# Hybrid encoder layer: queries, keys, latents and C values projected already transposed, gates and A values in 512-column chunks

**Trace summary.** How to read it: one execution, slowest core, us unless ns; L and a number is a source line. 1 busy time by engine, 2 the same in 40 slices (tenths; PEclk the granted TensorE clock), 3 DMA queues, 4 the chain that set the end, 5 groups by cost and what they waited for, 6 DMA issues and landing times. The chain is left out here.

```text
span 2296.0 us, 35766 instructions
## 1 busy us (share of the span) xinstructions
PE 1999.7 (87%) x11074; PEld 1753.2 (76%) x11074; DVE 1485.9 (65%) x2398; ACT 1066.5 (46%) x1612; POOL 206.2 (9%) x189
## 2 busy tenths in 40 slices
PE   5999998888888588979998938999609999999997
PEld 4999987787777567768888926888408888888885
DVE  4111135555555378869997635434498999999995
ACT  3111133333333267745555831111107878888884
POOL 2000001111111200000000000000001211111110
PEclk9999999999999889989999969999759999999998
DMA  5222244444443473301112354333329999999993
GB/s 172 96 101 98 74 165 163 162 158 151 158 157 107 146 242 98 94 29 37 37 38 76 106 182 154 120 120 111 142 117 327 392 394 400 395 394 400 394 393 116
DMA packets 170836, 414.01 MB, mean 180 GB/s; under 512 B 16976, under 2 KB 85600, under 8 KB 166272
## 3 DMA queue, kind: packets, MB, share of 16 engines
q1 hardware_dynamic: 137488, 355.33, 42.5%
q10 hardware_dynamic: 27264, 36.70, 4.8%
q0 software_dynamic: 6032, 21.36, 3.7%
HBM read 328.79 MB, written 84.54 MB: 180 GB/s over the span
## 5 line engine op out<-in xcount | busy, mean ns | idle before, releaser
L2089 DVE TENSOR_TENSOR e_lo<-raw,e_hi 128x1024 fp32r<-128x1024 f32 x384 | 468.3, 1279 | 31.2 <-ACT e_hi L2043 29.7
L2043 ACT ACTIVATE e_hi<-raw 128x1024 fp32r<-128x1024 f32 x384 | 388.9, 1065 | 50.2 <-PE Gps L1982 18.2
L684 PE MATMUL PG<-w_hi,hT_hi 128*128 128x372 f32 (+1 forms) x1024 | 349.8, 342 | 13.9 <-DVE hT_lo L486 5.8
L686 PE MATMUL PG<-w_hi,hT_lo 128*128 128x372 f32 (+1 forms) x1024 | 343.3, 335 | 0.0
L685 PE MATMUL PG<-w_lo,hT_hi 128*128 128x372 f32 (+1 forms) x1024 | 343.1, 335 | 0.0
L684 PEld LDWEIGHTS PG<-w_hi,hT_hi 128*128 128x128 f32 x1024 | 193.8, 189 | 18.9 <-issue 13.7
L355 ACT ACTIVATE p_out<-PG 128x372 f32<-128x372 f32 (+1 forms) x128 | 61.8, 483 | 303.8 <-PE PG L686 282.8
L685 PEld LDWEIGHTS PG<-w_lo,hT_hi 128*128 128x128 f32 x1024 | 193.9, 189 | 0.0
L686 PEld LDWEIGHTS PG<-w_hi,hT_lo 128*128 128x128 f32 x1024 | 193.4, 189 | 0.0
L502 DVE CAST w_hi<-w_raw 128x1536 fp32r<-128x1536 f32 x32 | 30.5, 955 | 209.7 <-DMA w_raw<-in_w_in 209.7
L719 PE MATMUL PT<-ident,stage 128*128 128x128 f32 (+1 forms) x592 | 75.0, 278 | 45.7 <-DVE stage L580 35.5
(11 more groups left out here) (274 smaller groups left out, 4218.7 us busy)
## 6 DMA issues: line engine op xcount, KB each, us to landing
raw<-in_w_exp_gate SPq DMA_DIRECT2D x128, 512.0 KB, 6.0
raw<-in_w_exp_up SPq DMA_DIRECT2D x128, 512.0 KB, 7.4
raw<-in_w_exp_down SPq DMA_DIRECT2D x128, 512.0 KB, 6.6
w_raw<-in_w_in SPq DMA_DIRECT2D x32, 768.0 KB, 5.9
s_sig<-p_out SPq DMA_DIRECT2D x64, 192.0 KB, 2.6
msig<-s_sig SPq DMA_DIRECT2D x48, 256.0 KB, 2.9
s_mix<-p_out SPq DMA_DIRECT2D x64, 186.0 KB, 1.9
pin<-s_mix SPq DMA_DIRECT2D x8, 1488.0 KB, 8.8
```

Of the source, the lines that this page charges most:

```text
L684: nc.tensor.matmul(out, hT_hi[:, k, ms], w_hi[par][:, k, 0:W], start=(k == 0), stop=False)
L686: mm = nc.tensor.matmul(out, hT_lo[:, k, ms], w_hi[par][:, k, 0:W], start=False, stop=(k == KT - 1))
L2043: nc.scalar.activation(e_hi[s % SPLIT][:], raw[(KT + SLOTS * j + s) % RAW][:], ACT.Copy).then_inc(S["w_hi"], 1)
L2089: nc.vector.tensor_tensor(e_lo[s % SPLIT][:], raw[at][:], e_hi[s % SPLIT][:].bitcast(F32), ALU.subtract)\
```

**Old kernel.**

- time, median of 3 runs: 2299.84 us (2294.93 to 2300.66)
- the profiled execution, span: 2296.0 us
- TensorE (PE) busy: 1999.7 us (87%)
- VectorE (DVE) busy: 1485.9 us (65%)
- ScalarE (ACT) busy: 1066.5 us (46%)
- GpSimd (POOL) busy: 206.2 us (9%)
- mean granted clock of TensorE: 0.953
- the three projection matmuls (L684 to L686), busy, 1024 each: 349.8, 343.3, 343.1 us
- TensorE transposes in the projection (L719), 592: 75.0 us

**Reference program.**

```python
h = rms_norm(x, norm_mix_g)
proj = h @ w_in                       # (1024, 6048)
qa, ka, va, cq, ckv, kr, qc, kc, vc, gates = split(proj)
# widths  512 512 512 384 256 32 512 128 128 3072
# A: q and k normalised over heads of 64; ALiBi; differential softmax; out rms_norm
# B: q = rms_norm(cq) @ w_uq, heads of 64 + 32 rotary; kv = rms_norm(ckv) @ w_ukv
#    q_rope, kr rotated by position; q and k normalised over 96; softmax
# C: q and k normalised over heads of 64; band of +-128 tokens; sink logit
merged = sum(sigmoid(gate_i) * (o_i @ w_branch_i) for i in (A, B, C))
x = x + merged @ w_o
x = x + expert_choice_ffn(rms_norm(x))   # 16 experts, 128 tokens each, width 1024
```

**Modification.**

`project` is rewritten. The columns of qa, ka, cq, ckv, kr, qc, kc and vc are computed transposed, in 20 blocks of 128 columns by 1024 tokens: the weights are the stationary operand and the input streams, 512 tokens a matmul; kr's 32 columns are repeated four times to fill a block. Ten more blocks follow for the latent up-projections (qr, qn, kn), now split like the rest. Sums of squares over a head are matmuls with a matrix of ones (fp32), rotation is a matmul with a swap matrix, and the inverse root is Ln and Exp with one correction step. High and low parts are stored from the transposed layout, with no TensorE transposes; `mix` and its rereading are gone. The B values, the A values and the gates are then made row by row in chunks of 512 columns. The queries of B are stored without their norm; its inverse is applied in attention as the scale of the exponential. Attention, merge and experts are otherwise as before, save for table loads placed by hand and the sources of the A and C values.

```diff
-N_MIX = COL_GATE
-NCH = 8
-W_MIX = N_MIX // NCH
-W_GATE = 3 * DM // NCH
...
+    blocks = ([("qa", i, COL_QA + P * i) for i in range(4)] + [("ka", i, COL_KA + P * i) for i in range(4)]
+              + [("cq", i, COL_CQ + P * i) for i in range(3)] + [("ckv0", 0, COL_CKV), ("ckv1", 1, COL_CKV + P), ("kr", 0, COL_KR)]
+              + [("qc", i, COL_QC + P * i) for i in range(4)] + [("kc", 0, COL_KC), ("vc", 0, COL_VC)])
+    NI = len(blocks)
+    blocks += [(name, j, None) for name, j in (("qr", 0), ("kn", 0), ("qr", 1), ("kn", 1), ("qn", 0), ("kn", 2), ("qn", 1), ("kn", 3),
+                                               ("qn", 2), ("qn", 3))]
+    NB = len(blocks)
+    kinds = [b[0] for b in blocks]
+    B_CKV1, B_KR, B_CQ2 = kinds.index("ckv1"), kinds.index("kr"), NI - 10
+    NCHUNK, NROW = 7, 8 + 8 * 7
+    NQ = NB + 1 + 4 * NCHUNK
+    HEADS64 = ("qa", "ka", "qc", "kc")
+    NORMED = HEADS64 + ("ckv1", "kn")
+    SUMMED = HEADS64 + ("ckv0", "ckv1", "kn")
+    TURNED = ("kr", "qr")
+    TOKENS = ("cq", "qr", "qn")
+    COPIED = ("kr", "qr", "vc")
...
+        st_hi = [sb(f"st_hi{i}", [P, SEQ]) for i in range(2)]
+        st_lo = [sb(f"st_lo{i}", [P, SEQ]) for i in range(2)]
...
+        PB = [st.enter_context(nc.psum_tensor(f"PB{i}", [P, 1024], F32)) for i in range(3)]
+        SS = st.enter_context(nc.psum_tensor("SS", [P, 1024], F32))
...
             @block.sync
...
+                    for s, buf in enumerate((st_hi[stage_at(b)], st_lo[stage_at(b)])):
...
+                            if name in ("qa", "qc"):
+                                at = 512 * i + 256 * hh + s * P
+                                for d in range(2):
+                                    sp.dma_start(D[name][:, 64 * d:64 * d + 64, at:at + P].rearrange("t p c -> p t c"),
+                                                 src.rearrange("p (t c) -> p t c", t=T)).then_inc(st_out[stage_at(b)], 16)
...
             @block.scalar
...
+                    nc.scalar.activation(sq[b % 2][:], src[:], ACT.Square).then_inc(S["sq"], 1)
...
+                    nc.scalar.activation(r0[:], src[:], ACT.Ln, bias=eps[:], scale=1.0 / W).then_inc(S["ln"], 1)
+                    act.wait_ge(S["ln"], n)
+                    nc.scalar.activation(r0[:], r0[:], ACT.Exp, scale=-0.5).then_inc(S["r0"], 1)
...
+                    nc.scalar.activation(av[:], r0[:], ACT.Square).then_inc(S["asq"], 1)
...
+                for n in range(1, NB + 1):
+                    b = n - 1
+                    if kinds[b] in SUMMED:
+                        square(b)
+                    elif kinds[b] in ("cq", "qn"):
+                        hi(b)
+                        square(b)
+                    else:
+                        copy(b)
...
+                    w_hi(n + 2)
...
+                    if kinds[b] in NORMED:
+                        inverse_root(b)
...
             @block.vector
...
+                def turn(b):
+                    n = nth(TURNED, b)
...
+                    nc.vector.tensor_tensor(dst[:], PB[b % 3][:], cosT[:], ALU.mult).then_inc(S["rx"], 1)
+                    dve.wait_ge(S["perm"], n)
+                    nc.vector.tensor_tensor(sq[b % 2][:], SS[:], sinT[:], ALU.mult).then_inc(S["ru"], 1)
+                    dve.wait_ge(S["ru"], n)
+                    dve.wait_ge(S["rx"], n)
+                    nc.vector.tensor_tensor(dst[:], dst[:], sq[b % 2][:], ALU.add).then_inc(S["rot"], 1)
...
+                def scale(b):
+                    n, W = nth(NORMED, b), width_of(b)
+                    src = SS
+                    if kinds[b] == "kn":
+                        src = vrow
+                        dve.wait_ge(S["sums"], nth(SUMMED, b))
+                        dve.wait_ge(S["krss"], 1)
+                        nc.vector.tensor_tensor(vrow[:], SS[:], krss[:], ALU.add).then_inc(S["v"], 1)
...
+                    nc.vector.scalar_tensor_tensor(out=av[:], in0=src[:], scalar=W * EPS, in1=av[:], op0=ALU.add, op1=ALU.mult)\
+                      .then_inc(S["a"], 1)
+                    dve.wait_ge(S["a"], n)
+                    nc.vector.scalar_tensor_tensor(out=av[:], in0=av[:], scalar=-3.0 * W, in1=r0[:], op0=ALU.add, op1=ALU.mult)\
+                      .then_inc(S["r"], 1)
...
+                    for c in (b - 1, b) if kinds[b] == "ckv1" else (b,):
+                        if kinds[c] != "ckv1" and c > 0:
+                            dve.wait_ge(S["lo"], value_before(c))
+                        nc.vector.scalar_tensor_tensor(out=(r0 if kinds[c] == "ckv1" else tv)[:], in0=PB[c % 3][:], scalar=gain_col(c),
+                                                       in1=av[:], op0=ALU.mult, op1=ALU.mult).then_inc(S["t"], 1)
...
             @block.tensor
...
+                def product(b, ks, hs):
+                    w, kk, base = slot_of(b), KT, None
+                    if b >= NI:
+                        kk, base = (2, 6) if kinds[b] == "kn" else (3, 3)
+                    for k in ks:
+                        at = slice(k * P, (k + 1) * P)
+                        top = [(hT_hi if base is None else WH)[:, k if base is None else base + k, halves[h]] for h in hs]
+                        low = [(hT_lo if base is None else WL)[:, k if base is None else base + k, halves[h]] for h in hs]
+                        for h, m in zip(hs, top):
+                            nc.tensor.matmul(PB[b % 3][:, halves[h]], WH[:, w, at], m, start=(k == 0), stop=False)
+                        for h, m in zip(hs, low):
+                            nc.tensor.matmul(PB[b % 3][:, halves[h]], WH[:, w, at], m, start=False, stop=False)
+                        for h, m in zip(hs, top):
+                            mm = nc.tensor.matmul(PB[b % 3][:, halves[h]], WL[:, w, at], m, start=False, stop=(k == kk - 1))
...
+                def after_one(b):
+                    k = kinds[b]
+                    if k in SUMMED:
+                        pe.wait_ge(S["sq"], square_no[b])
+                        if k != "ckv1":
+                            sums_free(b)
+                        for h in range(2):
+                            mm = nc.tensor.matmul(SS[:, halves[h]], (ones128 if k in ("ckv0", "ckv1") else ones64)[:], sq[b % 2][:, halves[h]],
+                                                  start=(k != "ckv1"), stop=(k != "ckv0"))
+                        mm.then_inc(S["sums"], 1)
...
+                        one = {"cq": ones128[:, 0:1], "qn": ones2[:], "qr": ones4[:]}[k]
...
+                            mm = nc.tensor.matmul(PB[b % 3][:, n * t:n * t + n], sq[b % 2][:, t * P:(t + 1) * P], one, start=True, stop=True)
+                        mm.then_inc(S["tok"], 1)
...
+                        nc.tensor.matmul(bank, top, WH[:, w, cols], start=(k == 0), stop=False)
+                        nc.tensor.matmul(bank, top, WL[:, w, cols], start=False, stop=False)
+                        mm = nc.tensor.matmul(bank, low, WH[:, w, cols], start=False, stop=last)
...
+                for n in range(1, NB):
+                    hs = (1,) if n == 1 else (0, 1)
+                    if n >= 3:
+                        bank_free(n - 3)
+                    pe.wait_ge(S["w_lo"], n + 1)
+                    if n < NI:
+                        product(n, range(0, 3), hs)
+                        if n == 1:
+                            pe.wait_ge(S["consts"], 2)
+                        after_one(n - 1)
+                        product(n, range(3, 6), hs)
+                        if n >= 2:
+                            after_two(n - 2)
+                        product(n, range(6, KT), hs)
+                    else:
+                        if n == NI:
+                            pe.wait_ge(S["lo"], split_no[B_CQ2])
+                            pe.wait_ge(S["lo"], split_no[B_CKV1])
+                        product(n, range(2 if kinds[n] == "kn" else 3), hs)
+                        after_two(n - 2)
+                        after_one(n - 1)
+                row(0)
+                row(1)
+                after_two(NB - 2)
+                row(2)
+                row(3)
+                after_two(NB - 1)
+                for i in range(4, NROW):
+                    row(i)
...
                     nc.scalar.activation(e[h % 4][:], PS[h % 2][:], ACT.Exp, bias=nb[:, h:h + 1],
+                                         scale=rq[:, bass.ds(t * B_HEADS + h, 1)],
                                          accum_out=sm[:, h:h + 1]).then_inc(B["exp"], 1)
```

More of the change, by code:

```diff
@@ L212, in n_blocks @@
[L212 to L217, removed]
+        WH = sb("WH", [P, 8, 1024], F32R)
+        WL = sb("WL", [P, 8, 1024], F32R)
+        raw = [sb(f"w_raw{i}", [P, 1024]) for i in range(3)]
+        sq = [sb(f"sq{i}", [P, SEQ]) for i in range(2)]
+        r0 = sb("r0", [P, SEQ])
+        av = sb("av", [P, SEQ])
+        tv = sb("tv", [P, SEQ])
@@ new lines, in project @@
+        st_hi = [sb(f"st_hi{i}", [P, SEQ]) for i in range(2)]
+        st_lo = [sb(f"st_lo{i}", [P, SEQ]) for i in range(2)]
+        cosT = sb("cosT", [P, SEQ])
```

(270 more changed lines are left out.)

919 lines of the change are left out of this document (413 added, 506 removed).

**After the run.** New time over old: 0.969, so faster.

| | before | after |
|---|---|---|
| time, median of 4 runs each | 2298.42 us (2294.93 to 2300.66) | 2226.55 us (2222.55 to 2229.15) |
| ratio, 95% interval | | 0.969 (0.9673 to 0.9707) |
| profiled execution, span | 2296.0 us | 2220.6 us |
| first projection matmul starts | 42.3 us | 25.1 us |
| last matmul of the projection stage ends | 781.9 us | 707.4 us |

The change makes the kernel 71.9 us faster, 3.1%, and all of it lies in the projection stage. The two spans differ by 75.4 us, the ends of the stage by 74.5 us, and from the first attention matmul on both kernels take the same time: 2296.0 - 804.94 before and 2220.6 - 729.48 after.

A forecast was written before the change was run, and what follows sets the result against it. It took the matmul engine to bound the projection: start 25, blocks 256, latent blocks 90, B values and change-over 22, chunks 308, about 700 us instead of 782. With some 15 us taken back: 2235 us, range 2205 to 2280.

The forecast's parts named there:

- The matmuls get longer by 45 us: Projection: 3072 matmuls (about 525 us) give way to 2508 of 512 columns (about 572 us), so that part lengthens by 45 us.
- The projection, which the matmul engine bounds: Projection stage of the old kernel: the matmul engine sets its time, being 98% busy in the first part.
- the transposes of heads go: Old projection: transposes of heads disappear, listed with rereading of mixed rows and waits between turns and gate tiles; no separate size.
- The other engines keep up in the 20 blocks: New projection's 20 blocks: ScalarE and VectorE passes take under 7 us a block beside 12.7 us of matmuls.
- In the ten latent blocks they don't: Ten latent blocks: matmuls take 4 to 6 us, element passes and handovers some 9 us each, 90 us in all.
- The B values and the change-over: New projection, making the B values and changing over between parts: 22 us.
- the term of 15 us held back: Some 15 us of the 80 gained were taken back for storing queries in 512-byte pieces and for a slower start.
- the bare sum: The new projection's parts added up, about 700 us instead of 782; for the whole kernel 2220 us.
- The strongest way to the other side: Query stores and two staging buffers hold blocks at 17 us, latent blocks at 13: 125 us more, 2345 us; slower: 0.06.

**Why the prediction was right, and where it missed.**

The forecast was 2235 us, in a range of 2205 to 2280; 2226.55 us was measured.

**Main cause.** In the old gate part each token tile went through a chain: squares, a reduction, a reciprocal root on GpSimd, scaling, rounding, subtraction, transposes, a copy, a store, through one staging buffer and one output buffer. The gate row tiles were interleaved with it in a fixed order, so the matmul engine waited for the chain again and again, 60 us in a gate part of 470. With the scaling, rounding and subtraction cut to 8 columns a head, and every matmul kept, the old kernel fell from 2297.1 to 2245.97 us. The same kind of cut in the new kernel, for the heads of A and C, moved 2226.55 to 2225.98 us. So the main cause is that the new layout takes these passes off the path, since each runs over 1024 tokens beside the next block's matmuls; for the heads of A and C this is shown from both sides. It is not shown for B's heads: the old cut reached them and the new one did not, and in the new latent blocks passes are still waited for. How much of the 71.9 us this cause makes up in the new kernel no run isolates.

**The split of the 75 us, by the traces.** The first projection matmul starts 17 us earlier (25.1 against 42.3 us), of which some 9 us are handed back by 45.5 us, an estimate: that stretch of 20.5 us holds 48 projection matmuls, 11 us of work. Multiplying the input by its weights is hardly shorter: 2304 matmuls at 0.227 us are 524 us, against 528 us (1536 at 0.170 us in the first part and 1536 at 0.1735 us in the gate part). Everything else was 212 us of the 740 between the first and the last projection matmul, and is 158 of 682: 54 us less. Of these, 31 us are idle time of the matmul engine: it was 64 us (4.4 in the first part, 60.1 in the gate part) and is 34 us (3.7 up to 45.5 us, 22.4 in the latent blocks, 6.7 at the B values, 1.0 in the rest). The old waits went, and about half as many us of new ones came with the latent blocks and B values. The other 23 us are the engine's own work, which no run splits up.

**"The matmuls get longer by 45 us": right in size, but it needs its other side.** The count of 2508 at 0.23 us was right; the chunks ran at 0.227. That gives 569 us against 528, 41 us longer. (The forecast's own figures, 2508 at 0.23 us, make 577 us and not the 572 that it wrote.) But 204 of the 2508 are the products of the latent blocks and the B values, which before were plain fp32 matmuls counted elsewhere. For the input projection alone, the padded columns of the rotary key are outweighed by wide matmuls, 0.444 ns a column instead of 0.457 and 0.452.

**"The projection, which the matmul engine bounds", and "the transposes of heads go": the sum was right, the reading was not.** The engine bounded the first part, but not the gate part. The prediction named transposes and waits together and priced neither. With 496 of the 592 transposes left out the old kernel fell by 12.1 us only, though they took 54 us of the matmul engine: 23 us came back as idle time, and 19 us because the granted clock fell from 0.99 to 0.94 and the remaining matmuls took longer. With the passes short as well, leaving them out gave 18.8 us. All 592 took some 64 us, and 46 plain fp32 matmuls at 0.83 to 0.87 us, some 40 us, came in their place, so that trade alone could give little; the passes were the gain.

**"The other engines keep up in the 20 blocks": right.** With 34 more sum matmuls the new kernel took 2252.36 us, 25.8 us more; 26 of them are in the blocks and moved the first latent block by 21.5 us. Blocks took 265.6 us for the 256 forecast: the transposes of the last four tiles of the input, the waits for them and a low clock at the start fall into this stretch.

**"In the ten latent blocks they don't": right.** 84.0 us instead of 90, with the matmul engine busy for 62.9 of 85.3. The B values and the change-over took 27.1 us instead of 22: two waits and a low clock. The chunks took 305.6 us instead of 308. In sum 707.4 us for 700.

**The step that failed is the term of 15 us held back** for 512-byte query stores and a slower start. With A's and C's queries stored as whole rows the kernel took 2225.71 us, 0.8 us less, so their pieces cost nothing; the start came at 25.1 us, for 25 forecast. The parts themselves exceeded the bare sum by 7 us, for the reasons just given. The strongest way to the other side, 17 us a block because of the stores and two staging buffers, did not come: a block took about 13 us. A trace of it is there once: at the end of the latent blocks ScalarE waited 8.83 us for a staging buffer to be stored, and the matmul engine's longest wait, 6.45 us, ended right after.

**What was luck.** The forecast adds up only parts of the new kernel. What goes, the main cause among it, never entered the number, so a good number says nothing on why the old kernel was slow. And it came within 8.5 us because the 15 us held back in error were half used up by parts that were forecast too short.

**What to carry to other kernels.**

Count what the busiest engine waits for, not only what it does: shortening its own work gives little where a chain of single-buffered passes sets the pace, and the time comes back as longer waits and, here, as a lower granted clock. Arrange a projection so that normalisation and splitting run over long free dimensions one block behind the matmuls. Before pricing a store layout by its pieces, look whether and where the staging buffer is waited for: here it was not in the 20 blocks, and once in the latent blocks.

**What the runs showed of the hardware that was not expected.**

The granted clock of the matmul engine fell where it waited: 0.89 in the latent blocks and 0.71 at the B values, against 1.00 in the chunks. After 6.45 us of idle time, the matmuls at 388.6 us started 0.43 us apart, the lower of its two levels (1.2 GHz), and later ones 0.23 us apart, at 2.4 GHz. So a wait there costs more than its length: the 12 matmuls from 388.61 to 393.89 us took 5.3 us, and at 0.227 us they would take 2.7. In the old kernel with most transposes left out the same held for a whole stage: its gate part had 83 us of idle time at a granted clock of 0.94, against 60 us at 0.99. The Trainium skill, "TensorE: Matmul & The Clock Gate", section "Wait — 56ns, not 53.3ns?", gives 426.7 ns for 512 columns at the lower level; the trace agrees.

A plain fp32 matmul of 512 columns costs 0.83 us where it is put between split-precision ones (26 more of them moved the first latent block by 21.5 us), nearly four of those at 0.227 us, although it is one line in the source and two in the trace.
